# One PSUM bank for attention scores, two for the turned probabilities

## Time and profile before

| what | value |
| --- | --- |
| time, median of 3 (lowest to highest) | 1181.19 us (1180.79 to 1182.04) |
| the profiled execution | 1180.96 us, span 1179.2 us |
| TensorE (PE) busy | 1158.5 us, 98% of the span |
| VectorE (DVE) busy | 356.3 us, 30% |
| ScalarE (ACT) busy | 451.7 us, 38% |
| GpSimd (POOL) busy | 489.9 us, 42% |
| granted TensorE clock, mean | 0.999 |
| attention stage, 450 to 572 us: TensorE busy | 117.70 of 122.00 us |

### The profile page before, as it was taken

The page is one execution under the profiler, slowest core; times in us unless marked ns, Lnnn a source line. Parts: engine busy times, 40 slices in busy tenths (PEclk is TensorE's granted clock), DMA queues, the critical chain, the costliest instruction groups (busy, mean ns, idle before and its releaser), DMA issues.

```text
span 1179.2 us, 15228 instructions
## 1 busy us (share of the span) xinstructions
PE 1158.5 (98%) x5664; PEld 965.3 (82%) x5664; DVE 356.3 (30%) x718; ACT 451.7 (38%) x740; POOL 489.9 (42%) x223
## 2 busy tenths in 40 slices
PE   9999999999999999999999999999999999999998
PEld 7888888888888778787778988878888888888886
DVE  2221221320005274655554204744131131130003
ACT  6232232331215456455625534545433232232113
POOL 5344354354442633222314853425435435434441
PEclk9999999999999999999999999999999999999999
DMA  6332323323232222111213442213332323222233
GB/s 201 97 101 90 106 89 102 93 92 104 89 108 72 72 90 90 41 55 49 89 55 110 158 161 90 84 49 120 101 95 92 104 89 106 89 96 101 90 107 108
DMA packets 84989, 113.03 MB, mean 96 GB/s; under 512 B 8846, under 2 KB 53964, under 8 KB 84940
## 3 DMA queue, kind: packets, MB, share of 16 engines
q1 hardware_dynamic: 84848, 112.34, 29.5%
q10 hardware_dynamic: 92, 0.02, 0.0%
HBM read 110.24 MB, written 2.10 MB: 95 GB/s over the span
## 4 chain that ended last, share of the span: by engine, by line
PE 61%; issue 25%; POOL 11%; DVE 2%; DMA 0%; ACT 0%; POOLq 0%; SPq 0%; DVEq 0%
PE bank L1426 20%; PE bank L1427 20%; PE bank L1430 20%; POOL w_lo L578 10%; PE bank L1467 1%; DVE h L1063 1%; DMA raw<-in_ffn_w_gu 0%; POOL q_lo L616 0%; POOL q_hi L616 0%; DVE tmp L1052 0%; DVE bank L1052 0%; PE bank L1503 0%; ACT xh L648 0%; PE bank L1488 0%; PE bank L1445 0%
## 5 line engine op out<-in xcount | busy, mean ns | idle before, releaser
L578 POOL TENSOR_TENSOR w_lo<-raw,w_hi 128x1024 fp32r<-128x1024 f32 x200 | 478.8, 2404 | 666.8 <-ACT w_hi L634 666.0
L1426 PE MATMUL bank<-xh,w_hi 128*128 128x512 f32 (+1 forms) x912 | 349.7, 383 | 1.2 <-POOL w_lo L578 1.1
L1427 PE MATMUL bank<-xh,w_lo 128*128 128x512 f32 (+1 forms) x912 | 348.4, 382 | 0.0
L1430 PE MATMUL bank<-xl,w_hi 128*128 128x512 f32 (+1 forms) x912 | 348.3, 382 | 0.0
L634 ACT ACTIVATE w_hi<-raw 128x1024 fp32r<-128x1024 f32 x200 | 209.0, 1057 | 350.2 <-DMA raw<-in_ffn_w_down 167.5
L1426 PEld LDWEIGHTS bank<-xh,w_hi 128*128 128x128 f32 x912 | 171.5, 188 | 34.9 <-POOL w_lo L578 1.5
L1430 PEld LDWEIGHTS bank<-xl,w_hi 128*128 128x128 f32 x912 | 171.4, 188 | 33.2
L1427 PEld LDWEIGHTS bank<-xh,w_lo 128*128 128x128 f32 x912 | 171.6, 188 | 31.9
L1426 PE MATMUL bank<-w_hi,mid_hi 128*128 128x512 f32 x352 | 137.3, 390 | 0.0
L1427 PE MATMUL bank<-w_hi,mid_lo 128*128 128x512 f32 x352 | 137.0, 389 | 0.0
L1430 PE MATMUL bank<-w_lo,mid_hi 128*128 128x512 f32 x352 | 137.0, 389 | 0.0
(11 more groups left out here) (232 smaller groups left out, 1216.4 us busy)
## 6 DMA issues: line engine op xcount, KB each, us to landing
raw<-in_ffn_w_gu SPq DMA_DIRECT2D x176, 256.0 KB, 2.9
raw<-in_ffn_w_down SPq DMA_DIRECT2D x88, 256.0 KB, 2.8
raw<-in_mix_w_in SPq DMA_DIRECT2D x48, 256.0 KB, 2.8
raw<-in_mem_w_kv SPq DMA_DIRECT2D x32, 256.0 KB, 3.1
raw<-in_mem_w_o SPq DMA_DIRECT2D x24, 256.0 KB, 2.9
raw<-in_mix_w_out SPq DMA_DIRECT2D x16, 256.0 KB, 3.0
raw<-in_mem_w_q SPq DMA_DIRECT2D x16, 256.0 KB, 2.8
h<-in_x SPq DMA_DIRECT2D x4, 512.0 KB, 5.4
```

The lines of the kernel that those rows point to most:

```text
L578: gp.tensor_tensor(w_lo[:, n % SLOTS, :], raw[:, n % SLOTS, :], w_hi[:, n % SLOTS, :].bitcast(F32), ALU.subtract).then_inc(lo_ready, 1)
L1426: pe.matmul(dst, w[0], x[0], start=start, stop=False, skip_group_check=loose)
L1427: pe.matmul(dst, w[1], x[0], start=False, stop=False, skip_group_check=loose)
L1430: return pe.matmul(dst, w[0], x[1], start=False, stop=stop, skip_group_check=loose)
```

```diff
@@ -438,16 +438,11 @@
         def key_hi(c):
             return (k_hi_a, k_hi_b)[c // 2][:, c % 2, :]
 
-        def fox_slot(u):
-
-            return u + min((u + 1) // TC + 1, FOX_H)
-
-        def cum_slot(hd):
-
-            return (TC + 1) * hd - 1 if hd else 0
-
-        def s_bank(k):
-            return bank[fox_slot(k) % 2]
+        def fp_bank(k):
+            return bank[1 + k % 2]
+
+        def cum_bank(hd):
+            return bank[3 if hd else 0]
 
         def key_width(i):
             return P * (i + 1)
@@ -818,7 +813,7 @@
                 act.wait_ge(cb_done, hd + 1)
                 if hd >= 2:
                     act.wait_ge(maxed, TC * (hd - 1))
-                act.activation(cum_b[:, hd % 2, :], bank[cum_slot(hd) % 2][:, :], ACT.Copy).then_inc(cb_ready, 1)
+                act.activation(cum_b[:, hd % 2, :], cum_bank(hd)[:, :], ACT.Copy).then_inc(cb_ready, 1)
 
             def fox_attention():
 
@@ -832,8 +827,6 @@
                     act.activation(fox_hi[r, hd // 2, :], bank[3][r, :], ACT.Copy).then_inc(y_h, 1)
 
                 for k in range(N_FOX + LATE + 2):
-                    if k < N_FOX - 1 and k % TC == TC - 1:
-                        cum_spread(k // TC + 1)
                     if k < N_FOX:
                         w = key_width(FOX_UNITS[k][1])
                         r = slice(k % 4, k % 4 + 1)
@@ -849,8 +842,10 @@
                         if hd:
                             act.wait_ge(pv_done, hd)
                         act.activation(pt_hi[:, 0:nk, i * P:(i + 1) * P],
-                                       bank[2][:, 0:nk * P].rearrange("p (j n) -> p j n", n=P),
+                                       fp_bank(k - LATE)[:, 0:nk * P].rearrange("p (j n) -> p j n", n=P),
                                        ACT.Copy).then_inc(pt_h, 1)
+                    if k % TC == 1 and k // TC + 1 < FOX_H:
+                        cum_spread(k // TC + 1)
                     output(k - LATE - 1)
                     if k == PAIR_TURN[1]:
                         in_evacuate(4, (0, 1))
@@ -1152,7 +1147,7 @@
                             dve.wait_ge(cb_ready, hd + 1)
                         if k >= PROBS:
                             dve.wait_ge(pturned, k - PROBS + 1)
-                        dve.tensor_tensor_reduce(prob[:, k % PROBS, 0:w], s_bank(k)[:, 0:w],
+                        dve.tensor_tensor_reduce(prob[:, k % PROBS, 0:w], bank[0][:, 0:w],
                                                  cum_b[:, hd % 2, 0:w], -1.0, -NEG, ALU.add, ALU.min,
                                                  accum_out=nmx[:, r]).then_inc(maxed, 1)
                     if 0 < k <= N_FOX:
@@ -1665,26 +1660,19 @@
 
             def cum_rows(hd):
 
-                pe.matmul(bank[cum_slot(hd) % 2][:, :], sel[:, hd:hd + 1].to_broadcast([P, P]), cum_hl[:, :],
+                pe.matmul(cum_bank(hd)[:, :], sel[:, hd:hd + 1].to_broadcast([P, P]), cum_hl[:, :],
                           start=True, stop=True).then_inc(cb_done, 1)
 
             def fox_attention():
-
-                def fox_free(slot):
-
-                    if slot >= 2:
-                        before = [(cb_ready, hd + 1) for hd in range(FOX_H) if cum_slot(hd) == slot - 2]
-                        before += [(maxed, u + 1) for u in range(N_FOX) if fox_slot(u) == slot - 2]
-                        pe.wait_ge(*before[0])
 
                 def scores(k):
                     hd, i = FOX_UNITS[k]
                     w = max(key_width(i), 2 * P)
-                    if i == TC - 1 and hd + 1 < FOX_H:
-                        fox_free(cum_slot(hd + 1))
-                        cum_rows(hd + 1)
-                    fox_free(fox_slot(k))
-                    dst, tok = s_bank(k)[:, 0:w], slice(i * P, (i + 1) * P)
+                    if k:
+                        pe.wait_ge(maxed, k)
+                    else:
+                        pe.wait_ge(cb_ready, 1)
+                    dst, tok = bank[0][:, 0:w], slice(i * P, (i + 1) * P)
                     c, part = hd // 2, slice(0, 2) if i else slice(1, 3)
                     if hd == FOX_H // 2 and i == 0:
                         pe.wait_ge(in_lo, 12)
@@ -1697,10 +1685,10 @@
                 def turn(k):
 
                     pe.wait_ge(normed, k + 1)
-                    if k:
-                        pe.wait_ge(pt_l, k)
+                    if k >= 2:
+                        pe.wait_ge(pt_l, k - 1)
                     for j in range(key_width(FOX_UNITS[k][1]) // P):
-                        last = pe.transpose(bank[2][:, j * P:(j + 1) * P], prob[:, k % PROBS, j * P:(j + 1) * P],
+                        last = pe.transpose(fp_bank(k)[:, j * P:(j + 1) * P], prob[:, k % PROBS, j * P:(j + 1) * P],
                                             ident[:, :])
                     last.then_inc(pturned, 1)
 
@@ -1714,6 +1702,8 @@
                         pe.wait_ge(y_l, hd)
                     else:
                         pe.wait_ge(pt_zero, 2)
+                    if hd + 2 < FOX_H:
+                        pe.wait_ge(cb_ready, hd + 3)
                     for j in range(TC):
                         c, q0 = hd // 2, min(j, 2) * P
                         last = three(bank[3][:, q0:SEQ],
@@ -1724,6 +1714,10 @@
                 for k in range(N_FOX + LATE + 1):
                     if k < N_FOX:
                         scores(k)
+                    if k % TC == 1 and k // TC + 1 < FOX_H:
+                        if k // TC >= 2:
+                            pe.wait_ge(y_l, k // TC - 1)
+                        cum_rows(k // TC + 1)
                     fill(k)
                     output(k - LATE - 1)
                     if 0 <= k - LATE < N_FOX:
```

## The result

The changed kernel takes 1184.44 us (median of 15 runs, 1183.12 to 1187.15), against 1181.21 us for the kernel before (median of 15 runs, 1180.61 to 1182.04). The ratio is 1.0026, with a 95% interval of 1.0018 to 1.0034: slower by about 3.2 us. The 15 times lie in two groups, five from 1183.12 to 1183.49 us and nine from 1184.37 to 1184.85 us, with one at 1187.15 us. The profiled execution took 1184.44 us with a span of 1182.7 us.

What follows compares the result with a forecast made beforehand. TensorE, working in program order, was taken to bound the stage, its losses reaching the end. Losses of 0.6 + 2.4 = 3.0 us, less some 0.3 us given back, led to 1183.9 us, within 1181.8 to 1186.6.

Steps and rivals of the forecast that it cites:

- The three places: Steps where scores must wait for VectorE's read of the unit before; together predicted to lose 0.6 + 2.4 = 3.0 us.
- the first two units: Stage start, no fill between units: scores could begin at 452.83, the read lasts until 453.33; about 0.6 us lost.
- the end of a head: Scores at 488.66, old head's last unit read until 489.84 behind projection evacuations: 1.2 us late, counted within the 2.4 us.
- the unit behind the decay product: Scores at 495.81, VectorE in a 2.64 us product, read behind it ends at 498.17: 2.4 us late.
- The second bank for turned probabilities: Predicted to take away four waits of a turn for `pt_lo` of the unit before, 2.5 us, where they stand.
- the dependence a turn loses: Wait on `pt_lo` returns one instruction later at the scores, read on top; free where the read ends first.
- two later waits of a turn: Later in the stage, two waits of a turn shrink a little, giving back some 0.3 us.

## Why the prediction was right, and which terms it lacked

**What bounds the stage.** The prediction said that TensorE works in program order, that the change adds no matmul and only exchanges waits, and that what is lost there reaches the end. This held: the delay of 3.5 us that the last attention unit has in the profiled execution is that of the span (1182.7 against 1179.2 us).

**The main cause.** The changed kernel is slower because one bank for scores makes TensorE wait for VectorE's read of the unit before, and in one step that read stands behind a decay product of 2.64 us. TensorE stood for 2.57 us there, where the kernel before could go on in its second score bank. (Of the product's 2.64 us some 1.4 us come from GpSimd, which works beside it: without that it took 1.22 us.) With the three decay products moved to other steps the changed kernel took 1180.47 us instead of 1184.44, while the same move in the kernel before brought 1181.05 down to 1179.73 us. The change costs 3.2 us with the products in front of the read (2.5 us when the changed kernel was run once more, 1183.51 against 1181.05 us) and 0.7 us without, which the times can't tell from nothing. What the move took away is thus the wait, and with it the clock's fall that followed it (below).

**The three places.** The prediction named three places where the scores would have to wait for the read. At the first two units, between which TensorE has no other work, it gave 0.6 us (0.55 measured). At the end of a head, where VectorE first takes projection blocks out of their banks, it gave 1.2 us. TensorE waited 1.23 us, but the unit began 2.14 us late in all, as the read itself began 0.9 us later than in the kernel before (490.07 against 489.16): 0.6 us of delay was carried in, and the forget-sum row, now computed earlier, had put 0.3 us ahead of what VectorE waits for. For the unit behind the decay product it gave 0.6 + 2.4 = 3.0 us, and 3.45 us was measured. The mechanism was right at all three, and the carried delay was 0.45 us too small: the read behind the product came 1.04 us late (498.80 against 497.76), not 0.6 us.

**The second bank for turned probabilities.** The prediction said that the dependence a turn loses comes back one instruction later. This held: the four waits of 2.5 us went, and six waits of 5.6 us for the read of the scores came. With one bank for turned probabilities and the rest of the change left in, the kernel took 1185.04 us, so the second one is worth some 0.6 us by the medians, in intervals that overlap, and 0.35 us by the traces, and not 2.5 us.

**What was given back.** The prediction allowed 0.3 us for two later waits of a turn (the step that turns a unit's probabilities). It came to 0.2 us: waits of 0.36 and 0.55 us gave way to waits of the scores of 0.27 and 0.44 us. It missed the larger term: the kernel before also waited 0.63 us for `pt_lo` in front of an output product, right behind the late unit, and the changed kernel doesn't. With that and the forget-sum matmul that no longer stands there, the delay fell from 3.41 to 2.23 us between units 14 and 15 in an execution of the changed kernel whose clock held.

**The clock.** The prediction had no term for it. After the 2.57 us hole the granted clock was at 0.50, 1.2 GHz, for some 3 us of work, which cost 1.4 us. In another execution of the same kernel the same hole left it at 1.00, and that one took 1182.93 us instead of 1184.44; the two run alike up to the hole and differ by 1.4 us behind it. The Trainium skill, "TensorE: Matmul & The Clock Gate", section "HAM oscillation — how this bites in real kernels", says that a pause between bursts of matmuls can send the engine back to half rate, so that the next burst starts cold. The pauses of its example are longer than this one. In the first execution a pause of 2.57 us, behind two shorter ones of 1.23 and 0.68 us, was followed by half rate all the same; the second, with pauses of 1.21, 0.65 and 2.58 us, shows that this need not happen.

**The sum.** The forecast was 2.7 us and 3.2 us was measured. The span grew by 2.0 us in the profiled execution whose clock held (1181.2 against 1179.2 us) and by 3.5 us in the one whose clock fell, and the forecast lies between the two. Two missing terms, one giving back about 1 us and one costing 1.4 us in about half of the executions (11 of 22, by their times), nearly cancelled. A part of the closeness is luck. The forget-sum rows' route through the output bank, of which the prediction made no term, cost nothing that can be measured: alone it took 1181.76 against 1181.24 us (0.9994 to 1.0013).

## What to carry to other kernels

A second PSUM bank is worth what its reader's queue makes it worth. Look at what stands in front of the reading instruction on its engine, in every step and not in the median one: here most reads ended in time, and one long elementwise product in front of a single read made most of the loss, the more so as GpSimd's work beside it made it twice as long. Where a buffer must go, move the long operations of the reading engine away from the reads first: this move alone took 1.3 us off the kernel before.

## What the runs showed of the hardware

- A hole of 2.57 us in TensorE's work was followed by a granted clock of 0.50 for some 3 us in one execution, and a hole of 2.58 us at the same place by 1.00 in another. The fall cost 1.4 us.
- The decay product of 128x1024 took 2.64 us while GpSimd's `w_lo` ran beside it (495.43 to 497.80 us) and 1.22 us without. From the end of `w_lo` to its own end it took 498.88 - 497.80 = 1.08 us: it had done little until then. The Trainium skill, "SBUF — State Buffer", section "Who interferes with whom", says that a VectorE instruction with two SBUF inputs contends with a GpSimd instruction that reads SBUF, and that the one that comes second is blocked. The trace agrees.
- In the profiled execution with only the forget-sum route changed (1183.61 us, where the median was 1181.76) the clock fell near the kernel's start. Its stretches, with the columns as above:

```profile
8.00:10.00 2.00, 0.61 (x5) 0.32 (x3) 0.20 (x1) 1.14 (x2) 0.00 (x0) 1.00 1.05 416
10.00:12.00 2.00, 1.58 (x7) 1.61 (x8) 1.21 (x4) 2.00 (x5) 1.94 (x1) 0.60 1.03 389
12.00:14.00 2.00, 2.00 (x12) 2.00 (x11) 1.36 (x5) 1.78 (x5) 2.00 (x2) 0.54 1.09 400
```

TensorE was busy for only 0.61 of 2.00 us before the fall, where in the profiled execution of the kernel before it was busy for 1.34 us and the clock stayed at 1.00. The attention stage began 2.4 us later than there. Its delays within the stage can be read, its total can't. A fall like this could make the single long times of the other runs (1185 to 1187 us), too; none of these was profiled.
